# Fixed PSUM banks, a later rotary step and an early copy of the output in the retention stage; one add moved from GpSimd to VectorE in the w_o stage

## The chip, the cores and the metric

One Trainium2 chip. The kernel runs as one program on all 8 cores, with no exchange between them. Core 2b+h computes half h (2048 tokens) of sequence b. The metric is the device time in microseconds of the slowest core.

## The reference, cut to what matters

One layer: adaLN-modulated RMSNorm, one wide projection, a retention branch and a gated convolution branch, merged, projected by w_o, added to the residual; then a squared-ReLU MLP and a final norm. The change touches the retention and the step that comes after w_o.

```python
u = _rmsnorm(h, norm1_w) * (1.0 + sc1) + sh1
q, k, v, og, cb, cc, cx, ga, gb = split(u @ w_in)
qh = _rotary(q, positions)                     # 4 heads x 128
kh = _rotary(k, positions) * 128 ** -0.5
ret = _head_groupnorm(_retention(qh, kh, vh), ret_gn_w)   # vh: 4 heads x 256
# _retention, chunk by chunk: scores = qh kh^T * decay; o = scores v + (qh * q_dec) state
#                             state = chunk_dec * state + (kh * k_dec)^T v
# _head_groupnorm: per token and head (o - mean) * rsqrt(var + EPS), times a weight
y_ret = (silu(og) * ret) @ w_ret_out
merged = sigmoid(ga) * y_ret + sigmoid(gb) * y_conv
h = h + g1 * (merged @ w_o)
u2 = _rmsnorm(h, norm2_w) * (1.0 + sc2) + sh2
h = h + g2 * (square(relu(u2 @ w_ff1)) @ w_ff2)
return _rmsnorm(h, final_norm_w)
```

## The kernel before, in words

The program is a list of operations that Python writes out in order (`S.op`). Each engine runs its own part of that list strictly in order; an operation waits by semaphore for the last writer of what it reads and for the readers of what it overwrites. So the place of a call in the Python text is the place in every engine's queue. Weights stream through a ring of five 1 MB slots, loaded from GpSimd's queue when a slot is released.

The stages, one after the other: modulation vectors and rotary tables; the prefix state of the first half (`pre_*`); the norm of the 2048 main tokens into X; the convolution branch and its output projection (`phase_Y`); the retention stage; the output gate and `phase_Y` again; the w_o stage (`O_mm`, `O_T`); the MLP in two blocks of 1024 tokens.

The retention stage works on 16 tiles of 128 tokens. For tile t: `R_A` projects q, k, v0, v1 (8 matmuls of 128x512 each, one PSUM bank each), then rotates q and k on VectorE with one add on GpSimd each (`rotary`, L447 to L454, into the shared buffers scr[5] and scr[6]), multiplies by the decays (L656, L661) and copies v to SBUF on ScalarE (L666, L667). `R_B` transposes q and k (copy L679), `R_C` makes the scores and multiplies by the mask (L687), `R_D` makes the output o (8 matmuls) and the state increment (4 matmuls), updates the state (L707, bf16 copy L710), takes mean and variance of o per head (L714 to L720, the power on GpSimd at L718), normalizes o from PSUM into SBUF (L726) and multiplies by the group norm weight on GpSimd (L729). `R_E` transposes that result into Y (L735). The loop runs one tile ahead with the projections:

```python
        R_A(0)
        for i in range(16):
            if i + 1 < 16: R_A(i + 1)
            R_B(i)
            if i >= 1: R_E(i - 1)
            R_C(i)
            R_D(i)
```

Six PSUM banks (`pa`) are handed out in turn by `nbank()`; a tile of this stage takes nine (four in `R_A`, one in `R_C`, four in `R_D`). Two more (`pt`) hold transposes.

In the w_o stage, `O_mm(t)` makes 16 matmuls into two banks, multiplies by the gate (L790, two halves, into the shared buffer scr[5]), adds the residual on GpSimd (L793), stores it from ScalarE's DMA queue, and calls `norm_mod`: sum of squares on ScalarE (L402), a small step on VectorE (L404), the power on GpSimd (L407), scaling on VectorE (L417), adding the shift on GpSimd (L420). `O_T(t)` transposes the result two tiles later.

Of the kernel before, what the change touches and what calls it, by code (L numbers as in the profile page):

```python
# [142 lines left out]
def build_program(dumps=(), stop_after=None):  # L143
# [35 lines left out]
    with ExitStack() as es:  # L179
# [58 lines left out]
        def SH(i, h):  # L238
            return ("scr", i, h)
# [170 lines left out]

        def norm_mod(xt_ap, xkeys):
            r_ap, rkey = norm_stats(xt_ap, xkeys)
            ti = 3 + ctr["tmp"] % 2
            ctr["tmp"] += 1
            xi = ctr["xs"] % 3
            ctr["xs"] += 1
            S.op("dve", lambda e: e.scalar_tensor_tensor(out=scr[ti][:, :], in0=xt_ap, scalar=r_ap, in1=S_t,  # L417
                                                         op0=ALU.mult, op1=ALU.mult),
                 reads=list(xkeys) + [rkey, ("AR", 2)], writes=SK(ti))
            S.op("pool", lambda e: e.tensor_tensor(out=xs_b[xi], in0=scr[ti][:, :], in1=B_t, op=ALU.add),  # L420
                 reads=SK(ti) + [("AR", 3)], writes=[("xs", xi)])
            return xi
# [225 lines left out]
        def R_A(t):  # L648
            p2 = t % 2
            bq, bk, bv0, bv1 = nbank(), nbank(), nbank(), nbank()  # L650
            for (slot, skey, b) in ((s_q, k_q, bq), (s_k, k_k, bk), (s_v0, k_v0, bv0), (s_v1, k_v1, bv1)):
                for k in R8:
                    mm(pa[b][:, :], ("pa", b), X[:, k, t * 128:(t + 1) * 128], [("X", k, t // 4)], slot[:, k, :], [skey], k == 0, k == 7)

            def decq(Rr, rkey):
                S.op("dve", lambda e: e.tensor_tensor(out=qh_b[p2].rearrange("p (h d) -> p h d", h=4),  # L656
                                                       in0=Rr.rearrange("p (h d) -> p h d", h=4), in1=qdec3, op=ALU.mult),
                     reads=[rkey, "qdec"], writes=[SH(3, p2)])

            def deck(Rr, rkey):  # L660
                S.op("dve", lambda e: e.tensor_tensor(out=kh_b[p2].rearrange("p (h d) -> p h d", h=4),  # L661
                                                       in0=Rr.rearrange("p (h d) -> p h d", h=4), in1=kdec3, op=ALU.mult),
                     reads=[rkey, "kdec"], writes=[SH(3, p2)])
            rotary(bq, t, decq)
            rotary(bk, t, deck)
            S.op("act", lambda e: e.copy(out=vt_b[p2][:, 0:512], in_=pa[bv0][:, :]), reads=[("pa", bv0)], writes=[("vt", p2)])  # L666
            S.op("act", lambda e: e.copy(out=vt_b[p2][:, 512:1024], in_=pa[bv1][:, :]), reads=[("pa", bv1)], writes=[("vt", p2)])  # L667

# [12 lines left out]
        def R_C(t):  # L681
            p2 = t % 2
            b = nbank()
            for h in range(4):
# [5 lines left out]
        def R_D(t):  # L690
            p2 = t % 2
            bo = [nbank(), nbank()]
            bd = [nbank(), nbank()]
            for h in range(4):
# [17 lines left out]
            for h in range(4):  # L712
                o_ap = pa[bo[h // 2]][:, (h % 2) * 256:(h % 2 + 1) * 256]
                S.op("dve", lambda e, h=h, o_ap=o_ap: e.bn_stats(out=bn6[:, p2, h, :], in_=o_ap), reads=[("pa", bo[h // 2])], writes=[("bn6", p2, h)])  # L714
                S.op("dve", lambda e, h=h: e.bn_aggr(out=mv[:, p2, h, :], in_=bn6[:, p2, h, :]), reads=[("bn6", p2, h)], writes=[("mv", p2)])
# [66 lines left out]
        def O_mm(t):  # L782
# [164 lines left out]
```

How the kernel before makes its waits and increments, by code:

```python
            def run_engine(e, eng):  # L95
                seen = {}
                for o in self.ops[e]:
                    need = {}
                    for d in o.deps:
                        if d.dma_key is not None:
                            key, val = ("d", d.dma_key), d.dma_count
                        else:
                            if not needs_sem(d, o):
                                continue
                            key, val = ("e", d.eng), d.count
                        if val > need.get(key, 0):
                            need[key] = val
                    for key, val in need.items():
                        if seen.get(key, 0) >= val:
                            continue
                        seen[key] = val
                        eng.wait_ge(dsem[key[1]] if key[0] == "d" else esem[key[1]], val)
                    ins = o.fn(eng)
                    if o.dma_key is not None:
                        ins.then_inc(dsem[o.dma_key], 16)
                    elif o.signal:
                        ins.then_inc(esem[e], 1)
                if e == "sp":
                    for o in final_ops:
                        eng.wait_ge(dsem[o.dma_key], o.dma_count)
```

## Time and profile before

| what | value |
|---|---|
| timed runs | 1831.27, 1946.53, 1996.59 us (median 1946.53) |
| profiled execution | 1837.68 us |
| its span, slowest core (core 3) | 1836.0 us |
| spans of all cores | 1806.7 to 1836.0 us |
| busy share: PE, DVE, ACT, POOL | 74%, 29%, 23%, 33% |
| retention stage | about 310 us, from 636 to 946 us |
| w_o stage, tiles only | from 1165 to 1313 us |

All durations are from the one profiled execution, whose time is 1.7 us above its span. Its time stands 0.35% above the fastest of the three runs and 5.6% below their median. PE is TensorE, DVE VectorE, ACT ScalarE, POOL GpSimd; L454 is line 454 of the kernel. A group of instructions in the trace carries the line, the tiles written and read, the number of instructions, and what ended the idle time before it.

### The profile page before, as it was taken

What the parts mean: (1) busy time and instruction counts of PE and PEld (TensorE: products, weight loads), DVE (VectorE), ACT (ScalarE), POOL (GpSimd) and SP (SyncE); (2) the same over time, 40 slices, a digit from 0 to 9 for tenths busy, and PEclk for the clock granted to TensorE, in tenths of its full rate; (3) what the DMA queues carried; (4) which work ended last, traced back from release to release, by engine and by line L of the source; (5) the groups of instructions that cost most, each with busy time, mean ns of one, the idle gap of its engine ahead of it and who ended that gap; (6) DMA issues with size and microseconds to landing.
All of it is one profiled execution on the core that took longest, in us unless ns stands there. A gap on an engine that the chain in (4) does not pass through costs nothing.

```text
span 1836.0 us, 19893 instructions; the slowest of 8 cores (1806.7 to 1836.0 us)
## 1 busy us (share of the span) xinstructions
PE 1354.4 (74%) x6432; PEld 624.5 (34%) x6432; DVE 525.4 (29%) x1030; ACT 427.1 (23%) x700; POOL 614.1 (33%) x521
## 2 busy tenths in 40 slices
PE   3078714697999866666559995556599969799966
PEld 0033312343444333333324442222244424244422
DVE  5145534653522244444410121132100002100112
ACT  0043333221221133333333110022233001233001
POOL 1054454000000032323246332356576213466122
PEclk8589955898999988888869997788799979899988
DMA  9821182005053300000044026933585373865353
GB/s 142 152 70 58 47 160 70 6 1 69 1 69 47 46 1 1 1 0 1 1 52 74 13 46 113 203 115 123 119 137 83 86 126 119 150 103 78 83 123 118
DMA packets 91877, 138.00 MB, mean 75 GB/s; under 512 B 4608, under 2 KB 75264, under 8 KB 91776
## 3 DMA queue, kind: packets, MB, share of 16 engines
q0 software_dynamic: 71760, 72.36, 28.1%
q1 hardware_dynamic: 15408, 47.59, 8.3%
q10 hardware_dynamic: 4608, 16.78, 2.4%
q8 instruction: 54, 0.88, 0.2%
q14 instruction: 47, 0.39, 0.1%
HBM read 192.29 MB, written 16.78 MB: 114 GB/s over the span
## 4 chain that ended last, share of the span: by engine, by line
PE 51%; DMA 15%; DVE 12%; POOL 11%; issue 7%; ACT 3%; DVEq 0%; ACTq 0%; POOLq 0%; SPq 0%
PE pa L306 50%; POOL xsT L420 4%; DMA y<-scr 3%; DMA ring<-w_ff 3%; DVE scr L417 3%; DMA scr<-b_ada_rep 3%; DMA ring<-w_o 2%; POOL scr L454 2%; DMA ring<-w_in 2%; POOL rstd L407 2%; ACT scr L726 2%; ACT scr L402 1%; POOL scr L793 1%; DVE scr L871 1%; DVE bn L714 1%
## 5 line engine op out<-in xcount | busy, mean ns | idle before, releaser
L306 PE MATMUL pa<-X,ring 128*128 128x512 bf16 x2560 | 578.3, 385 | 38.3 <-ACT scr L568 13.9
L306 PEld LDWEIGHTS pa<-X,ring 128*128 128x128 bf16 x2560 | 253.3, 99 | 351.3 <-issue 58.9
L306 PE MATMUL pa<-ring,Z 128*128 128x512 bf16 x1152 | 288.6, 409 | 23.0 <-DMA ring<-w_o 12.5
L428 PE MATMUL pt<-ident_s,xsT 128*128 128x128 bf16 x512 | 51.3, 261 | 227.2 <-POOL xsT L420 207.1
L402 ACT ACTIVATE scr<-scr 128x1024 f32<-128x1024 f32 x64 | 67.7, 1058 | 484.1 <-POOL scr L866 169.1
L306 PEld LDWEIGHTS pa<-ring,Z 128*128 128x128 bf16 x1152 | 118.7, 104 | 176.1 <-issue 64.4
L306 PE MATMUL pa<-ring,X 128*128 128x512 bf16 x512 | 139.2, 434 | 43.8 <-ACT scr L726 20.3
L420 POOL TENSOR_TENSOR xsT<-scr,AR 128x1024 bf16<-128x1024 f32 x48 | 112.6, 2345 | 76.1 <-DVE scr L417 68.2
L306 PE MATMUL pa<-ring,Y 128*128 128x512 bf16 x512 | 120.5, 389 | 22.1 <-DMA ring<-w_ff 22.1
L858 DVE TENSOR_TENSOR scr<-pa,G_t 128x512 f32<-128x512 f32 x32 | 22.1, 689 | 372.0 <-PE pa L306 372.0
L428 PEld LDWEIGHTS pt<-ident_s,xsT 128*128 128x128 bf16 x512 | 39.6, 116 | 243.5 <-issue 243.2
L306 PE MATMUL pa<-Y,ring 128*128 128x512 bf16 x512 | 120.9, 379 | 0.0
L841 ACT ACTIVATE scr<-pa 128x512 f32<-128x512 f32 x128 | 76.2, 597 | 156.6 <-PE pa L306 93.9
L306 PEld LDWEIGHTS pa<-ring,X 128*128 128x128 bf16 x512 | 56.0, 111 | 123.8 <-issue 82.1
L245 POOL DMA_DIRECT2D ring<-w_in x19 | 17.2, 908 | 240.4 <-PE pa L306 240.4
L407 POOL TENSOR_TENSOR rstd<-var,mhalf 128x1 f32<-128x1 f32 x64 | 35.1, 549 | 176.2 <-DVE var L404 136.6
L454 POOL TENSOR_TENSOR scr<-scr 128x512 f32<-128x512 f32 x48 | 60.7, 1265 | 64.7 <-DVE scr L452 60.0
L844 POOL TENSOR_TENSOR Y<-scr 128x512 bf16<-128x512 f32 x64 | 66.0, 1041 | 44.1 <-ACT scr L841 42.5
L306 PEld LDWEIGHTS pa<-ring,Y 128*128 128x128 bf16 x512 | 51.0, 100 | 86.4 <-issue 29.1
L844 POOL TENSOR_TENSOR Z<-scr 128x512 bf16<-128x512 f32 x64 | 66.6, 1040 | 36.9 <-ACT scr L841 34.6
L613 ACT ACTIVATE scr<-pa 128x512 f32<-128x512 f32 x64 | 38.2, 597 | 174.7 <-PE pa L306 174.7
L417 DVE SCALAR_TENSOR_TENSOR scr<-scr,rstd,AR 128x1024 f32<-128x1024 f32 x48 | 61.7, 1285 | 50.7 <-POOL rstd L407 50.7
(102 smaller groups left out, 1222.8 us busy)
## 6 DMA issues: line engine op xcount, KB each, us to landing
ring<-w_ff POOLq DMA_DIRECT2D x32, 1024.0 KB, 13.7
ring<-w_in POOLq DMA_DIRECT2D x19, 1024.0 KB, 24.5
scr<-x_main SPq DMA_DIRECT2D x32, 512.0 KB, 3.6
scr<-h1s SPq DMA_DIRECT2D x32, 512.0 KB, 4.4
ring<-w_ada POOLq DMA_DIRECT2D x12, 1024.0 KB, 18.9
scr<-x_pre SPq DMA_DIRECT2D x16, 512.0 KB, 3.7
h1s<-scr ACTq DMA_DIRECT2D x16, 512.0 KB, 2.6
y<-scr ACTq DMA_DIRECT2D x16, 512.0 KB, 4.5
```

The lines of the kernel that those rows point to most:

```text
L306: S.op("pe", lambda e: e.matmul(out, lhsT, rhs, start=start, stop=stop), reads=list(lkeys) + list(rkeys), writes=[okey])
L402: S.op("act", lambda e: e.activation(out=scr[ti][:, :], in_=xt_ap, func=AF.Square, accum_out=ss[:, col:col + 1]), reads=xkeys, writes=SK(t ...
L407: S.op("pool", lambda e: e.tensor_tensor(out=rstd[:, col:col + 1], in0=var[:, col:col + 1], in1=mhalf[:, 0:1], op=ALU.pow), reads=[("var", ...
L417: S.op("dve", lambda e: e.scalar_tensor_tensor(out=scr[ti][:, :], in0=xt_ap, scalar=r_ap, in1=S_t, op0=ALU.mult, op1=ALU.mult), reads=list ...
L420: S.op("pool", lambda e: e.tensor_tensor(out=xs_b[xi], in0=scr[ti][:, :], in1=B_t, op=ALU.add), reads=SK(ti) + [("AR", 3)], writes=[("xs", ...
L428: S.op("pe", lambda e, k=k: e.transpose(pt[pi][:, k * 128:(k + 1) * 128], src_bf[:, k * 128:(k + 1) * 128], ident[:, :]), reads=[srckey, " ...
L454: S.op("pool", lambda e: e.tensor_tensor(out=Rr, in0=A, in1=Bq, op=ALU.add), reads=[SH(5, 0), SH(5, 1)], writes=[SH(6, 0)])
L613: S.op("act", lambda e, sg=sg, bg=bg: e.activation(out=sg, in_=pa[bg][:, :], func=AF.Sigmoid), reads=[("pa", bg)], writes=[SH(0, si)])
L726: S.op("act", lambda e, h=h, o_ap=o_ap: e.activation(out=on[:, h * 256:(h + 1) * 256], in_=o_ap, func=AF.Identity, scale=grs[:, p2, h:h + ...
L841: S.op("act", lambda e, r=r, b=b: e.activation(out=r, in_=pa[b][:, :], func=AF.Relu), reads=[("pa", b)], writes=[SH(6, ri)])
L844: S.op("pool", lambda e, r=r, dst=dst: e.tensor_tensor(out=dst, in0=r, in1=r, op=ALU.mult), reads=[SH(6, ri)], writes=hid_keys(f, [tb2]))
L858: S.op("dve", lambda e, b=b, tmpb=tmpb, n=n: e.tensor_tensor(out=tmpb, in0=pa[b][:, :], in1=G_t[:, n * 512:(n + 1) * 512], op=ALU.mult), r ...
```

## The change

It does five things.

1. The retention stage no longer takes banks in turn: q, k, v0, v1 always use banks 0 to 3, the scores bank 4, o banks 2 and 3, the state increment banks 5 and 4.
2. `R_A` keeps only the matmuls. A new function `R_A2` holds the copies of v (now ahead of the rotary steps) and the rotary steps with their decays.
3. `R_A2(i + 1)` is called after `R_C(i)`, where all of `R_A(i + 1)` came before `R_B(i)`.
4. After each pair of heads, ScalarE copies o from PSUM to SBUF (two copies of 128x512 for each tile); the statistics and the normalization then read SBUF, the latter in place.
5. In the w_o stage alone, the shift of `norm_mod` is added on VectorE and no longer on GpSimd.

```diff
-            S.op("pool", lambda e: e.tensor_tensor(out=xs_b[xi], in0=scr[ti][:, :], in1=B_t, op=ALU.add),
+            S.op(add_eng, lambda e: e.tensor_tensor(out=xs_b[xi], in0=scr[ti][:, :], in1=B_t, op=ALU.add),
                  reads=SK(ti) + [("AR", 3)], writes=[("xs", xi)])
...
         def R_A(t):
             p2 = t % 2
-            bq, bk, bv0, bv1 = nbank(), nbank(), nbank(), nbank()
-            for (slot, skey, b) in ((s_q, k_q, bq), (s_k, k_k, bk), (s_v0, k_v0, bv0), (s_v1, k_v1, bv1)):
+            for (slot, skey, b) in ((s_q, k_q, 0), (s_k, k_k, 1), (s_v0, k_v0, 2), (s_v1, k_v1, 3)):
                 for k in R8:
                     mm(pa[b][:, :], ("pa", b), X[:, k, t * 128:(t + 1) * 128], [("X", k, t // 4)], slot[:, k, :], [skey], k == 0, k == 7)
+        def R_A2(t):
...
-            rotary(bq, t, decq)
-            rotary(bk, t, deck)
-            S.op("act", lambda e: e.copy(out=vt_b[p2][:, 0:512], in_=pa[bv0][:, :]), reads=[("pa", bv0)], writes=[("vt", p2)])
-            S.op("act", lambda e: e.copy(out=vt_b[p2][:, 512:1024], in_=pa[bv1][:, :]), reads=[("pa", bv1)], writes=[("vt", p2)])
+            S.op("act", lambda e: e.copy(out=vt_b[p2][:, 0:512], in_=pa[2][:, :]), reads=[("pa", 2)], writes=[("vt", p2)])
+            S.op("act", lambda e: e.copy(out=vt_b[p2][:, 512:1024], in_=pa[3][:, :]), reads=[("pa", 3)], writes=[("vt", p2)])
+            rotary(0, t, decq)
+            rotary(1, t, deck)
...
         def R_C(t):
-            b = nbank()
+            b = 4
...
         def R_D(t):
-            bo = [nbank(), nbank()]
-            bd = [nbank(), nbank()]
+            bo = [2, 3]
+            bd = [5, 4]
+            on = scr[p2]
             for h in range(4):
...
+                if h % 2 == 1:
+                    hb = h // 2
+                    S.op("act", lambda e, hb=hb: e.copy(out=on[:, hb * 512:(hb + 1) * 512], in_=pa[bo[hb]][:, :]),
+                         reads=[("pa", bo[hb])], writes=[SH(p2, hb)])
...
-                S.op("dve", lambda e, h=h, o_ap=o_ap: e.bn_stats(out=bn6[:, p2, h, :], in_=o_ap), reads=[("pa", bo[h // 2])], writes=[("bn6", p2, h)])
+                S.op("dve", lambda e, h=h, o_sb=o_sb: e.bn_stats(out=bn6[:, p2, h, :], in_=o_sb), reads=[SH(p2, h // 2)], writes=[("bn6", p2, h)])
...
-                S.op("act", lambda e, h=h, o_ap=o_ap: e.activation(out=on[:, h * 256:(h + 1) * 256], in_=o_ap, func=AF.Identity,
+                S.op("act", lambda e, h=h, o_sb=o_sb: e.activation(out=o_sb, in_=o_sb, func=AF.Identity,
                                                                    scale=grs[:, p2, h:h + 1], bias=gnm[:, p2, h:h + 1]),
...
         R_A(0)
+        R_A2(0)
         for i in range(16):
             if i + 1 < 16:
                 R_A(i + 1)
...
             R_C(i)
+            if i + 1 < 16:
+                R_A2(i + 1)
             R_D(i)
...
-            pend[t] = norm_mod(scr[xi][:, :], SK(xi))
+            pend[t] = norm_mod(scr[xi][:, :], SK(xi), add_eng="dve")
```

## Rows read from the trace of the kernel before

**Rows 1.** Windows view, retention stage: each engine's busy us and count, PEclk, DMA share, GB/s.
```profile
636.00:946.00 310.00, 191.21 (x1000) 97.88 (x999) 132.08 (x360) 103.54 (x190) 92.06 (x64) 0.82 0.01 2
```

**Rows 2.** Timeline, one whole retention tile: start, us, engine, line, tiles, count, idle before.
```profile
746.11 1.42 DVE L707 SCALAR_TENSOR_TENSOR state<-state,pa 128x256 f32<-128x256 f32 x4 [2.09 <-PE pa L306]
...
751.75 2.33 ACT L726 ACTIVATE scr<-pa,gnm,grs 128x256 f32<-128x256 f32 x4 [3.68 <-DVE gnm L720]
...
754.23 2.34 POOL L729 TENSOR_TENSOR xsT<-scr,AR 128x1024 bf16<-128x1024 f32 x1 [2.83 <-ACT scr L726]
...
756.53 1.26 POOL L454 TENSOR_TENSOR scr<-scr 128x512 f32<-128x512 f32 x1
...
757.89 0.69 DVE L656 TENSOR_TENSOR scr<-scr,qdec_s 128x512 bf16<-128x512 f32 x1 [4.75 <-POOL scr L454]
...
758.50 0.68 DVE L447 TENSOR_TENSOR scr<-pa,AR 128x512 f32<-128x512 f32 x1
...
760.25 1.26 POOL L454 TENSOR_TENSOR scr<-scr 128x512 f32<-128x512 f32 x1 [2.46 <-DVE scr L452]
761.62 0.69 DVE L661 TENSOR_TENSOR scr<-scr,kdec_s 128x512 bf16<-128x512 f32 x1 [1.57 <-POOL scr L454]
762.23 0.68 DVE L687 TENSOR_TENSOR scr<-pa,mask_s 128x512 bf16<-128x512 f32 x1
...
765.45 1.42 DVE L707 SCALAR_TENSOR_TENSOR state<-state,pa 128x256 f32<-128x256 f32 x4 [2.54 <-PE pa L306]
```

**Rows 3.** Timeline, the same tile: sixteen projection matmuls in a row.
```profile
753.12 3.61 PE L306 MATMUL pa<-ring,X 128*128 128x512 bf16 x16 [2.35 <-ACT scr L726]
```

**Rows 4.** Timeline, first retention tile: mask multiply and first state update.
```profile
648.20 0.68 DVE L687 TENSOR_TENSOR scr<-pa,mask_s 128x512 bf16<-128x512 f32 x1
...
651.39 1.42 DVE L707 SCALAR_TENSOR_TENSOR state<-state,pa 128x256 f32<-128x256 f32 x4 [2.51 <-PE pa L306]
```

**Rows 5.** Timeline, last two retention tiles: state update, weighting, transposes, scores, mask.
```profile
918.79 1.41 DVE L707 SCALAR_TENSOR_TENSOR state<-state,pa 128x256 f32<-128x256 f32 x4 [2.54 <-PE pa L306]
...
927.25 2.34 POOL L729 TENSOR_TENSOR xsT<-scr,AR 128x1024 bf16<-128x1024 f32 x1 [2.89 <-ACT scr L726]
...
929.74 1.01 PE L428 MATMUL pt<-ident_s,xsT 128*128 128x128 bf16 x8 [9.78 <-POOL xsT L729]
...
930.55 0.63 PE L306 MATMUL pa<-scr 128*128 128x128 bf16 x4
...
931.29 0.69 DVE L687 TENSOR_TENSOR scr<-pa,mask_s 128x512 bf16<-128x512 f32 x1 [6.66 <-PE pa L306]
```

**Rows 6.** Groups by line and form, ScalarE: busy us, mean ns of one, idle before, releaser.
```profile
L726 ACT ACTIVATE scr<-pa,gnm,grs 128x256 f32<-128x256 f32 x64 | 34.3, 561 | 62.5 <-DVE gnm L720 59.5
...
L580 ACT ACTIVATE scr<-scr,convw_s 128x512 f32<-128x512 f32 x32 | 23.1, 722 | 65.9 <-DVE scr L578 65.9
...
L568 ACT COPY scr<-pa 128x512 f32<-128x512 f32 x32 | 18.7, 584 | 64.0 <-PE pa L306 64.0
...
L679 ACT COPY scr<-pt 128x1024 bf16<-128x1024 bf16 x16 | 16.3, 1017 | 0.0
...
L518 ACT CAST state_bf<-state 128x1024 bf16<-128x1024 f32 x1 | 1.0, 1044 | 5.3 <-DVE state L489 5.3
```

**Rows 7.** Timeline, one tile of the w_o stage on VectorE and GpSimd.
```profile
1205.34 2.35 POOL L793 TENSOR_TENSOR scr<-scr 128x1024 f32<-128x1024 f32 x1
...
1209.80 0.55 POOL L407 TENSOR_TENSOR rstd<-var,mhalf 128x1 f32<-128x1 f32 x1 [2.11 <-PE pa L306]
1210.45 1.28 DVE L417 SCALAR_TENSOR_TENSOR scr<-scr,rstd,AR 128x1024 f32<-128x1024 f32 x1 [0.80 <-POOL rstd L407]
1211.65 1.28 DVE L790 TENSOR_TENSOR scr<-pa,G_t 128x512 f32<-128x512 f32 x2
1211.94 2.34 POOL L420 TENSOR_TENSOR xsT<-scr,AR 128x1024 bf16<-128x1024 f32 x1 [1.59 <-DVE scr L417]
...
1214.24 2.34 POOL L793 TENSOR_TENSOR scr<-scr 128x1024 f32<-128x1024 f32 x1
```

More of the change, by code:

```diff
@@ L409, in norm_stats, with norm_mod @@
             return rstd[:, col:col + 1], ("rstd", col)
-        def norm_mod(xt_ap, xkeys):
+        def norm_mod(xt_ap, xkeys, add_eng="pool"):
             r_ap, rkey = norm_stats(xt_ap, xkeys)
@@ L649, in R_A @@
             p2 = t % 2
-            bq, bk, bv0, bv1 = nbank(), nbank(), nbank(), nbank()
-            for (slot, skey, b) in ((s_q, k_q, bq), (s_k, k_k, bk), (s_v0, k_v0, bv0), (s_v1, k_v1, bv1)):
+            for (slot, skey, b) in ((s_q, k_q, 0), (s_k, k_k, 1), (s_v0, k_v0, 2), (s_v1, k_v1, 3)):
                 for k in R8:
                     mm(pa[b][:, :], ("pa", b), X[:, k, t * 128:(t + 1) * 128], [("X", k, t // 4)], slot[:, k, :], [skey], k == 0, k == 7)
+        def R_A2(t):
+            p2 = t % 2
             def decq(Rr, rkey):
                 S.op("dve", lambda e: e.tensor_tensor(out=qh_b[p2].rearrange("p (h d) -> p h d", h=4),
-                                                       in0=Rr.rearrange("p (h d) -> p h d", h=4), in1=qdec3, op=ALU.mult),
+                                                      in0=Rr.rearrange("p (h d) -> p h d", h=4), in1=qdec3, op=ALU.mult),
                      reads=[rkey, "qdec"], writes=[SH(3, p2)])
@@ L661, in deck @@
                 S.op("dve", lambda e: e.tensor_tensor(out=kh_b[p2].rearrange("p (h d) -> p h d", h=4),
-                                                       in0=Rr.rearrange("p (h d) -> p h d", h=4), in1=kdec3, op=ALU.mult),
+                                                      in0=Rr.rearrange("p (h d) -> p h d", h=4), in1=kdec3, op=ALU.mult),
                      reads=[rkey, "kdec"], writes=[SH(3, p2)])
-            rotary(bq, t, decq)
-            rotary(bk, t, deck)
-            S.op("act", lambda e: e.copy(out=vt_b[p2][:, 0:512], in_=pa[bv0][:, :]), reads=[("pa", bv0)], writes=[("vt", p2)])
-            S.op("act", lambda e: e.copy(out=vt_b[p2][:, 512:1024], in_=pa[bv1][:, :]), reads=[("pa", bv1)], writes=[("vt", p2)])
+            S.op("act", lambda e: e.copy(out=vt_b[p2][:, 0:512], in_=pa[2][:, :]), reads=[("pa", 2)], writes=[("vt", p2)])
+            S.op("act", lambda e: e.copy(out=vt_b[p2][:, 512:1024], in_=pa[3][:, :]), reads=[("pa", 3)], writes=[("vt", p2)])
+            rotary(0, t, decq)
+            rotary(1, t, deck)
         def R_B(t):
@@ L712, in R_D @@
             for h in range(4):
-                o_ap = pa[bo[h // 2]][:, (h % 2) * 256:(h % 2 + 1) * 256]
-                S.op("dve", lambda e, h=h, o_ap=o_ap: e.bn_stats(out=bn6[:, p2, h, :], in_=o_ap), reads=[("pa", bo[h // 2])], writes=[("bn6", p2, h)])
+                o_sb = on[:, h * 256:(h + 1) * 256]
+                S.op("dve", lambda e, h=h, o_sb=o_sb: e.bn_stats(out=bn6[:, p2, h, :], in_=o_sb), reads=[SH(p2, h // 2)], writes=[("bn6", p2, h)])
                 S.op("dve", lambda e, h=h: e.bn_aggr(out=mv[:, p2, h, :], in_=bn6[:, p2, h, :]), reads=[("bn6", p2, h)], writes=[("mv", p2)])
@@ L722, in R_D @@
                  reads=[("mv", p2), ("grs", p2)], writes=[("gnm", p2)])
-            on = scr[p2]
             for h in range(4):
-                o_ap = pa[bo[h // 2]][:, (h % 2) * 256:(h % 2 + 1) * 256]
-                S.op("act", lambda e, h=h, o_ap=o_ap: e.activation(out=on[:, h * 256:(h + 1) * 256], in_=o_ap, func=AF.Identity,
+                o_sb = on[:, h * 256:(h + 1) * 256]
+                S.op("act", lambda e, h=h, o_sb=o_sb: e.activation(out=o_sb, in_=o_sb, func=AF.Identity,
                                                                    scale=grs[:, p2, h:h + 1], bias=gnm[:, p2, h:h + 1]),
-                     reads=[("pa", bo[h // 2]), ("grs", p2), ("gnm", p2)], writes=[SH(p2, h // 2)])
+                     reads=[SH(p2, h // 2), ("grs", p2), ("gnm", p2)], writes=[SH(p2, h // 2)])
             S.op("pool", lambda e: e.tensor_tensor(out=xs_b[p2], in0=on[:, :], in1=gnw, op=ALU.mult),
```

## The prediction, made before the changed kernel was run

> **What bounds the kernel now.** I read the chain of waits first, in order of time. Outside the two stages that the change touches it is almost all matmuls and weight loads, and no instruction there changes, so I looked at two stretches. The stage table gives the retention stage 310 us, of which PE is busy 191 at a granted clock of 0.82 [rows 1]: PE is not its limit. The timeline of one tile shows the limit, a closed ring of single steps, one engine at a time [rows 2]. From state update to state update it takes 765.45 - 746.11 = 19.34 us: 5.64 to the normalization (state, statistics, GpSimd's power), 2.48 to GpSimd's weighting, 2.30 until that lets GpSimd go on with the next tile's q add, 1.36 to the q decay, 0.61 to the k rotary, 1.75 to the k add, 1.37 to the k decay, 0.61 to the mask, and 3.22 from the mask over PE's output and increment matmuls to the next state update. These parts sum to 19.34. The q rotary's three VectorE steps are missing from it: in this code they stand behind the statistics, with nothing after them to wait for but GpSimd, and run while ScalarE normalizes and GpSimd weights. Over the 14 tiles from the first state update to the last but one [rows 4, 5] the mean is (918.79 - 651.39)/14 = 19.10 us, which I use as the ring of before.
>
> In the w_o stage the ring goes through GpSimd's queue [rows 7]: residual add to power 4.46, power to scaling 0.65, scaling to shift add 1.49, shift add to the next residual add 2.30; 8.90 us for a tile. The gate multiply (L790) runs beside the shift add.
>
> **The change, part by part: the retention order.** VectorE's queue for tile i is now: mask(i), q rotary(i+1), q decay, k rotary, k decay, state(i), statistics(i). VectorE is in order, and PE, which goes R_A, R_B, R_E(i-1), R_C(i), R_D, reaches the scores only after the transposes R_E, which want GpSimd's weighting. So the new ring is again one closed chain. From the mask(i), with the pitches of before: to the q rotary 0.61, q rotary to add 1.75 (as for k), add to q decay 1.36, to the k rotary 0.61, to the k add 1.75, to the k decay 1.37, to the state update 0.61 [rows 2]; the sum is 8.06. Then 5.64 to the normalization and 2.48 to the weighting [rows 2], 2.49 to the R_E transposes, 0.81 to the scores, 0.74 to the next mask [rows 5], where the last tile runs just this stretch. Together 20.22 us.
>
> What went out is the mask-to-state trip through PE (3.22, now 0.61 of queue after the k decay) and GpSimd's weighting ahead of the q add (2.30, no longer a link). What came in: the q rotary ahead of its add (0.61 + 1.75), and the way back through R_E, R_C and mask (2.49 + 0.81 + 0.74). PE's stay of 0.81 + 0.74 was measured after 9.78 us of idling at the lower clock (eight transposes in 1.01 us); at 2.4 GHz about half of it goes, which makes 19.5 the lower end.
>
> The output and increment matmuls are hidden: they wait for P and for the v copies, which sit in ScalarE's queue behind the R_E copy (1.02 us), so they start some 1.2 to 1.7 us after the mask begins and end by 4.4 us, while the state update wants them at 8.06. If that cover went, each us of lateness beyond 8.06 would be a us per tile.
>
> **Early copy of o.** Two more ScalarE copies of 0.58 us (L568) [rows 6] a tile, 1.2 us, done long before the statistics at about 9.4 us, so nothing on the chain. Normalizing from SBUF has no row. The nearest pair is the 1024-wide copies: 1017 ns from PSUM, 1044 from SBUF, so +0.03 us each. The far pair, 512 wide, differs by 138 ns (722 from SBUF, 584 from PSUM), but the first also carries a scale. A gain has no row in its favour, so the bounds are 0 and +0.14; I take the near pair, +0.03 x 4 = +0.12 a tile; the upper end is +0.55. The statistics read SBUF too: two VectorE multiplies of the same shape, one from PSUM, one from SBUF, take 0.68 and 0.69 [rows 2], so I take 0 and +-0.04 a tile for the four.
>
> The Trainium skill (VectorE: DVE Perf Modes, the section on the TRN2 errata) gives VectorE a fixed 58 cycles from SBUF and 120 from PSUM, so by it each statistics step would be 62 cycles or 0.065 us shorter, an estimate of 0.26 us a tile and 3.6 us in all off the sum. The pair in rows 2 shows no such difference for a two-input step; for the one-input step no run yet shows it.
>
> **Sum for the retention.** The ring is 20.22 + 0.12 = 20.34 against 19.10: +1.24 for 14 tiles, +17.4 us. Bounds: 19.5 gives +6, 20.8 (with +0.55) gives +24. The start adds once: before, the rotary of tile 1 lay beside its own matmuls, and mask to state took 651.39 - 648.20 = 3.19 [rows 4]; now the rotary stands between, 8.06: +4.9. The last tile has no next one to rotate and keeps its path.
>
> **Fixed banks.** Bank 0 is free when the q rotary(i+1) has read it, 2.2 us after the mask begins; bank 1 at about 6.0; banks 2 and 3 when o is copied, by 4.5. Sixteen projection matmuls take 3.61 us at the higher clock [rows 3], so 32 end 11 to 18 us after the mask, at 2.4 or 1.2 GHz, before R_E's data at 18.67. Cost nothing, unless that cover fails (second rival).
>
> **The shift add on VectorE.** Its shape is that of the scaling, 1.28 us [rows 7]. GpSimd's 2.34 leaves the ring, but the next tile's gate multiply now queues behind the add, and GpSimd's residual add waits for both halves of it. New ring: 4.46 + 0.65, scaling to add 1.38 (1.28 plus the 0.10 that GpSimd's end at 757.79 to VectorE's start at 757.89 shows for a wait [rows 2]), add to gate 1.20, gate 1.28, and 0.21 to GpSimd: 9.18 us. Against 8.90: +0.28 for 15 tiles, +4.2; the last tile is 1.2 shorter. I take +3, between 0 and +4. The residual loads on SP and the h1s stores on ScalarE keep their places; GpSimd, left idle, has nothing else to do.
>
> **Total.** 17.4 + 4.9 + 3 = +25 us on the profiled 1837.7: 1863. Own range of this case: 6 + 4.9 + 0 = +11 to 24 + 4.9 + 4.2 = +33, so 1849 to 1871. The base is 0.35% above the fastest run shown and 5.6% below their median; the forecast is for an execution like the profiled one. Two per cent, 37 us, is about what a measurement of this kernel can tell from no change.
>
> **Rivals.** First, the split overlaps more than I see: the ring doesn't close through the weighting and R_E but through ScalarE's queue. After the normalization (13.70 after the mask) ScalarE needs 2.33 for its four steps and 1.02 for the copy of q and k [rows 2, 6], then 0.15 to PE and 0.74 to the mask: 17.9, so -1.2 x 14 + 4.9 + 3 = -9, about 1829. For it speaks that R_C reads nothing of tile i-1's weighting; against it that R_E stands ahead of R_C in PE's queue. More than 2% faster would need a ring under 16, that is, the rotary beside the statistics, and one in-order VectorE queue excludes that.
>
> Second, slower: PE becomes the bound. With four fixed banks the projections of a tile can't start before its predecessor is rotated. If the clock stays at 1.2 GHz through them (the stage's 0.82 says that it does for a part), PE's own ring counts: output and increment from 1.2 to 1.7 after the mask, 12 matmuls of 256 columns at 0.23 (3.61/16, as half the columns at half the clock; 2.7 in all), 32 projections 14.4 (four times 3.61), R_B's eight transposes 0.9, R_E 0.81, R_C 0.74: 20.8 to 21.3. It decides from the point where the projections take over 14 us. Then +1.7 to +2.2 x 14 + 4.9 + 3 = +32 to +39, 1869 to 1877; with the dear normalization on top up to 1884. For it: the PE queue has little spare at that clock. Against: once a run of matmuls is under way, these rows go at 3.61 for sixteen, the higher clock.
>
> Third, the change does nothing for the stage: the PE clock stays high, the statistics become cheaper, the ring is 19.1 to 19.4, and only the start and the w_o stage count: 1841 to 1848.
>
> **How the numbers follow.** Forecast 0.57; PE-bound 0.22, of which 0.16 lies above 2%; nothing in the ring 0.12; the overlap 0.07, nearly all within 2%; something unseen 0.02. The range leaves out most of the overlap case and the top of the PE-bound one: 1838 to 1882. Faster by over 2%: 0.05; within: 0.77; slower: 0.18.
>
> **What would show it.** In the changed trace: the state updates 20.3 us apart; the first of them 8 us behind its mask; VectorE idle for 6 to 7 us ahead of each mask, put down to PE; PE idle ahead of R_E, put down to the weighting; the shift add at 1.28 us with the gate multiply right behind it and residual adds 9.2 apart. I am wrong if R_C doesn't wait for R_E, if PE has no idle time ahead of R_E, or if SBUF-fed statistics and normalization differ by more than 0.1 us a step.

## The result, and the profile after

The changed kernel takes 1867.4 us (median of ten runs) where the kernel before takes 1838.5 (median of ten on the same chip): a ratio of 1.016, 95% interval 1.014 to 1.018, or +30 us. The median of 1946.53 shown ahead of the prediction came from three runs, two of which took 6% and 9% longer than the third; the ratios here leave such slow runs out. The profiled execution is 1870.9 us with a span of 1868.9 on core 7.

The windows view of the retention stage of the changed kernel, same columns as [rows 1]:

```profile
636.00:970.00 334.00, 188.03 (x992) 102.79 (x992) 131.63 (x360) 123.81 (x222) 89.29 (x61) 0.74 0.02 3
```

From the first mask multiply to the last copy of `R_E` the stage takes 324 us where it took 299, and in these windows PE is no busier (188 us against 191); the granted clock fell from 0.82 to 0.74. One whole tile of the changed kernel in the timeline, the counterpart of [rows 2]:

```profile
774.16 0.69 DVE L689 TENSOR_TENSOR scr<-pa,mask_s 128x512 bf16<-128x512 f32 x1 [6.85 <-PE pa L306]
...
774.77 0.68 DVE L447 TENSOR_TENSOR scr<-pa,AR 128x512 f32<-128x512 f32 x1
...
776.46 1.26 POOL L454 TENSOR_TENSOR scr<-scr 128x512 f32<-128x512 f32 x1 [3.99 <-DVE scr L452]
...
777.82 0.69 DVE L658 TENSOR_TENSOR scr<-scr,qdec_s 128x512 bf16<-128x512 f32 x1 [1.51 <-POOL scr L454]
777.88 7.59 PE L306 MATMUL pa<-ring,X 128*128 128x512 bf16 x32
...
780.12 1.27 POOL L454 TENSOR_TENSOR scr<-scr 128x512 f32<-128x512 f32 x1 [2.40 <-DVE scr L452]
781.49 0.69 DVE L663 TENSOR_TENSOR scr<-scr,kdec_s 128x512 bf16<-128x512 f32 x1 [1.51 <-POOL scr L454]
782.10 1.40 DVE L714 SCALAR_TENSOR_TENSOR state<-state,pa 128x256 f32<-128x256 f32 x4
...
787.86 2.48 ACT L732 ACTIVATE scr<-scr,gnm,grs 128x256 f32<-128x256 f32 x4 [3.86 <-DVE gnm L727]
...
790.54 2.34 POOL L735 TENSOR_TENSOR xsT<-scr,AR 128x1024 bf16<-128x1024 f32 x1 [3.15 <-ACT scr L732]
...
793.03 1.01 PE L428 MATMUL pt<-ident_s,xsT 128*128 128x128 bf16 x8 [7.12 <-POOL xsT L735]
...
793.84 0.63 PE L306 MATMUL pa<-scr 128*128 128x128 bf16 x4
...
794.57 0.69 DVE L689 TENSOR_TENSOR scr<-pa,mask_s 128x512 bf16<-128x512 f32 x1 [6.92 <-PE pa L306]
```

This is the closed chain of the prediction, link for link: mask, both rotaries, state update 7.94 after the mask, normalization 5.76 later, weighting 2.68 later, transposes, scores and the next mask 4.03 later. The 32 projections end at 785.47, 11.3 after the mask, and PE then idles until the weighting is done. Where the waits of PE and of VectorE's mask multiply went, from 660 to 940 us (us in total, times, longest):

```profile
PE pt L428 <- POOL xsT L735: 98.9, 14, 7.2
PE pa L306 <- DVE scr L447: 12.9, 9, 1.5
PE pa L306 <- ACT vt L666: 6.7, 5, 1.4
```

```profile
L689 DVE TENSOR_TENSOR scr<-pa,mask_s x14: 690/692/692, 671.8 to 938.1; 128x512 bf16<-128x512 f32 x14
its engine sat idle before it (us, times) until:
  PE pa L306: 96.3, 14
```

First tile and last but one in the timeline of the changed kernel, against [rows 4, 5]:

```profile
651.21 0.69 DVE L689 TENSOR_TENSOR scr<-pa,mask_s 128x512 bf16<-128x512 f32 x1 [18.99 <-PE pa L306]
...
659.27 1.41 DVE L714 SCALAR_TENSOR_TENSOR state<-state,pa 128x256 f32<-128x256 f32 x4
...
946.14 1.41 DVE L714 SCALAR_TENSOR_TENSOR state<-state,pa 128x256 f32<-128x256 f32 x4
```

Mask to first state update is 8.06; the ring is (946.14 - 659.27)/14 = 20.49 us against 19.10 (20.49 to 20.50 on the eight cores, against 18.93 to 19.17). The groups by line of the steps that changed their source (busy us, mean ns of one, idle before), against [rows 6]; the statistics from PSUM took 406 ns before:

```profile
L732 ACT ACTIVATE scr<-scr,gnm,grs 128x256 f32<-128x256 f32 x52 | 29.8, 596 | 52.4 <-DVE gnm L727 50.0
L721 DVE BATCH_NORM_STATS2 bn<-scr 128x6 f32<-128x256 f32 x56 | 22.9, 409 | 0.0
...
L705 ACT COPY scr<-pa 128x512 f32<-128x512 f32 x26 | 15.2, 586 | 12.0 <-PE pa L306 12.0
```

One tile of the w_o stage in the timeline of the changed kernel, against [rows 7]:

```profile
1235.25 2.34 POOL L802 TENSOR_TENSOR scr<-scr 128x1024 f32<-128x1024 f32 x1 [4.12 <-DVE scr L799]
...
1239.70 0.55 POOL L407 TENSOR_TENSOR rstd<-var,mhalf 128x1 f32<-128x1 f32 x1 [2.11 <-DVE var L404]
...
1240.35 1.29 DVE L417 SCALAR_TENSOR_TENSOR scr<-scr,rstd,AR 128x1024 f32<-128x1024 f32 x1 [0.80 <-POOL rstd L407]
1241.74 1.23 DVE L420 TENSOR_TENSOR xsT<-scr,AR 128x1024 bf16<-128x1024 f32 x1
...
1242.88 1.28 DVE L799 TENSOR_TENSOR scr<-pa,G_t 128x512 f32<-128x512 f32 x2
...
1244.31 2.34 POOL L802 TENSOR_TENSOR scr<-scr 128x1024 f32<-128x1024 f32 x1 [4.06 <-DVE scr L799]
```

The gate multiply (L799) stands right behind the shift add (L420), and the residual add waits for it. From the first residual add (1198.62) to the last (1335.49) is 136.87, 9.12 a tile; the same stretch before is 132.6, 8.84 a tile. From the last residual add to the end of its shift add it takes 7.7 us where it took 8.9.

So the 30 us lie where the change is: 14 x 1.39 = 19.5 in the ring, 4.9 at its start, 0.4 in the last tile, 4.2 in the w_o stage less 1.3 in its last tile: 27.7. The 2 us left are within what cores differ by outside the two stages: the first mask multiply, which comes before any changed work, starts between 631 and 648 us on the eight cores of before, between 637 and 651 on those of the changed kernel.

### The profile page after: what moved, and what is told of

Its sections match the earlier page's. It is cut to its first block, busy times and chain, and to the rows that moved or that the text cites. A ratio compares the mean times of both kernels' runs of the same rounds, so it can differ in the third digit from the quotient of the medians.

```text
span 1868.9 us, 19918 instructions; the slowest of 8 cores (1842.9 to 1868.9 us)
## 1 busy us (share of the span) xinstructions
PE 1359.7 (73%) x6432; PEld 632.0 (34%) x6432; DVE 544.3 (29%) x1046; ACT 447.7 (24%) x732; POOL 577.7 (31%) x505
## 4 chain that ended last, share of the span: by engine, by line
PE 49%; DMA 15%; DVE 14%; POOL 11%; issue 6%; ACT 4%; DVEq 1%; ACTq 0%; POOLq 0%; SPq 0%
PE pa L306 47%; DMA y<-scr 3%; DVE scr L417 3%; DMA ring<-w_ff 3%; POOL xsT L420 3%; DMA scr<-b_ada_rep 3%; DMA ring<-w_o 2%; POOL xsT L735 2%; ACT scr L732 2%; DMA ring<-w_in 2%; POOL rstd L407 2%; PE pt L428 2%; POOL scr L454 2%; ACT scr L402 1%; POOL scr L802 1%
## 5 line engine op out<-in xcount | busy, mean ns | idle before, releaser
L306 PE MATMUL pa<-ring,Z 128*128 128x512 bf16 x1152 | 298.9, 420 | 21.3 <-DMA ring<-w_o 13.6
L428 PE MATMUL pt<-ident_s,xsT 128*128 128x128 bf16 x512 | 57.4, 281 | 320.1 <-POOL xsT L420 138.9
L428 PEld LDWEIGHTS pt<-ident_s,xsT 128*128 128x128 bf16 x512 | 43.8, 125 | 338.2 <-issue 338.0
L306 PE MATMUL pa<-ring,X 128*128 128x512 bf16 x512 | 123.5, 401 | 10.5 <-DMA ring<-w_in 10.0
L420 POOL TENSOR_TENSOR xsT<-scr,AR 128x1024 bf16<-128x1024 f32 x32 | 75.1, 2347 | 51.6 <-DVE scr L417 46.8
```

Of the source, the lines that this page charges most:

```text
L306: S.op("pe", lambda e: e.matmul(out, lhsT, rhs, start=start, stop=stop), reads=list(lkeys) + list(rkeys), writes=[okey])
L420: S.op(add_eng, lambda e: e.tensor_tensor(out=xs_b[xi], in0=scr[ti][:, :], in1=B_t, op=ALU.add), reads=SK(ti) + [("AR", 3)], writes=[("xs" ...
L428: S.op("pe", lambda e, k=k: e.transpose(pt[pi][:, k * 128:(k + 1) * 128], src_bf[:, k * 128:(k + 1) * 128], ident[:, :]), reads=[srckey, " ...
```

## The experiments

My theory: the whole loss is the order. With rotary(i+1) behind the mask of tile i, and R_E ahead of R_C on PE, rotary, statistics, normalization, weighting, transposes and scores form one chain in which nothing overlaps. Rivals: PE at the lower clock under fixed banks, or dearer steps from SBUF, and in the w_o stage no effect at all. In the table each ring is split into its four links, means of 14 tiles, from the timeline of the slowest core of each run (us):

| kernel | mask to state | state to normalization | to weighting | to next mask | ring |
|---|---|---|---|---|---|
| before | 2.95 | 5.67 | 2.49 | 7.99 | 19.10 |
| changed | 8.05 | 5.75 | 2.64 | 4.06 | 20.49 |
| rotary in its old place (3) | 3.27 | 5.80 | 2.66 | 7.99 | 19.72 |
| early copy alone (4) | 3.27 | 5.79 | 2.64 | 7.98 | 19.69 |
| scores first (5) | 8.06 | 5.76 | 2.63 | 1.53 | 17.99 |
| banks in turn (6) | 8.05 | 5.73 | 2.63 | 3.60 | 20.01 |
| no early copy (7) | 8.07 | 5.71 | 2.49 | 6.97 | 23.24 |

**1. The moved add alone.** The kernel before with one edit:

```diff
-            pend[t] = norm_mod(scr[xi][:, :], SK(xi))
+            pend[t] = norm_mod(scr[xi][:, :], SK(xi), add_eng="dve")
```

> The kernel before with one edit: in the w_o stage the shift is added on VectorE. Theory (the ring goes through the queues, and the gate multiply of the next tile stands behind the moved add): residual adds 9.1 us apart against 8.84, +4 us over 15 tiles, the last tile 1.2 us shorter, +3 us in all, ratio 1.0016; the retention stage as before, 19.1 us a tile. Rival (GpSimd's time bounds that stage, so 2.34 us less on it shortens a tile): residual adds under 8 us apart, 10 us or more less in all, ratio 0.994.

Measured: ratio 1.002 (0.999 to 1.004). Residual adds are 9.11 apart against 8.84, +4.1 us over 15 tiles less the shorter last one. In the time this can't be told from nothing; in the trace the mechanism is plain: GpSimd gives 2.34 us away, and VectorE's in-order queue puts the add ahead of the gate multiply for which GpSimd then waits.

**2. The retention part alone.** The changed kernel with the add back on GpSimd:

```diff
-            pend[t] = norm_mod(scr[xi][:, :], SK(xi), add_eng="dve")
+            pend[t] = norm_mod(scr[xi][:, :], SK(xi))
```

> The changed kernel with the shift add back on GpSimd: the retention part of the change alone. Theory: the ring stays at 20.5 us a tile and the first state update 8.06 us behind its mask, the w_o stage is back at 8.84 us a tile; +25 us on before, ratio 1.0135. Rival (the moved add costs more than its stage shows, by what it does to the stages behind it): ratio under 1.010.

Measured: ratio 1.017 (1.013 to 1.022), ring 20.50, mask to first state 8.07, residual adds 8.92 apart, where I expected the 8.84 of before. Nearly the whole loss is the retention part. Runs 3, 5, 6, 7 and 8 start from this kernel.

**3. The rotary back in its old place**, fixed banks and early copy kept:

```diff
                 R_A(i + 1)
+                R_A2(i + 1)
...
-            if i + 1 < 16:
-                R_A2(i + 1)
             R_D(i)
```

> The retention part alone, with the v copies and the rotary step called right behind the projections again, so that they stand ahead of the mask in VectorE's queue; fixed banks, early copy and v copies first all stay. Theory (the place of the rotary step in VectorE's queue is the whole cost): the ring is that of before plus the dearer normalization, 19.25 us a tile, the first state update 3.2 us behind its mask, ratio 1.000 to 1.002. Rival (the fixed banks or the early copy cost): 20.4 us a tile or more, ratio 1.012.

Measured: ratio 1.007 (1.005 to 1.010), ring 19.72, mask to first state 3.2. The place of the rotary is more than half of the loss, as the theory has it, but I expected 19.25: half a us per tile comes from the banks or the copy. I took the banks for it, and made run 4.

**4. The early copy alone**: the kernel before, banks in turn and rotary in its old place, but o copied to SBUF as soon as it is made:

```diff
+                if h % 2 == 1:
+                    hb = h // 2
+                    S.op("act", lambda e, hb=hb: e.copy(out=on[:, hb * 512:(hb + 1) * 512], in_=pa[bo[hb]][:, :]),
+                         reads=[("pa", bo[hb])], writes=[SH(p2, hb)])
...
-                S.op("dve", lambda e, h=h, o_ap=o_ap: e.bn_stats(out=bn6[:, p2, h, :], in_=o_ap), ...
+                S.op("dve", lambda e, h=h, o_sb=o_sb: e.bn_stats(out=bn6[:, p2, h, :], in_=o_sb), ...
...
```

> The kernel before with the early copy of o alone (statistics and normalization from SBUF; banks in turn, rotary in its old place, shift add on GpSimd). It takes apart the half us per tile by which the run with the rotary in its old place but fixed banks (ring 19.72) lay above 19.10 + 0.12. Theory (the fixed banks cost it, because PE ends the projections early, idles, and does the output and increment matmuls at the lower clock): ring 19.25, mask to first state 3.2, ratio 1.001 to 1.003. Rival (the early copy costs it, as two more steps in ScalarE's queue and a dearer normalization): ring 19.7, ratio 1.006 to 1.008.

Measured: ratio 1.006 (1.004 to 1.008), ring 19.69. The rival held and my reading of run 3 fell: with the rotary in its old place the fixed banks cost 0.03 us, the copy 0.59. The table splits that: 0.15 for the normalization, 0.12 ahead of it, and 0.32 between mask and state, where no changed instruction lies. PE's waits in this stretch (660 to 930 us), first the kernel before, then run 4:

```profile
PE pa L306 <- DVE scr L687: 47.8, 14, 4.2
PE pa L306 <- ACT scr L726: 20.3, 8, 3.2
```

```profile
PE pa L306 <- DVE scr L693: 74.8, 14, 5.5
PE pt L428 <- POOL xsT L739: 34.0, 14, 3.4
```

Before, PE's projections had to wait for banks until the normalization (L726) had read o. The copy frees them, PE is done earlier, and idles up to 5.5 us ahead of the output matmuls instead of up to 4.2. Those matmuls lie on the ring, and now find the lower clock. In the fourteen tiles between the first and the last, the 256-column ones follow each other at 0.21 us (1.2 GHz) in every tile of run 4, and the link from mask to state takes 3.2 to 3.3 us. In the kernel before six of the fourteen, with PE idle for 2.4 to 2.5 us ahead of them, begin at 0.11 (2.4 GHz) and take 2.3 to 2.8 us; the other eight, with 4.0 to 4.2 us of idling, take 3.2 to 3.3 as in run 4. By group (busy us, mean ns), before and run 4:

```profile
L306 PE MATMUL pa<-vt,scr 128*128 128x256 bf16 x112 | 33.4, 383 | 47.8 <-DVE scr L687 47.8
```

```profile
L306 PE MATMUL pa<-vt,scr 128*128 128x256 bf16 x112 | 37.7, 414 | 74.8 <-DVE scr L693 74.8
```

The granted clock of the stage is 0.75 in run 4 against 0.82. Taking a wait away from PE made PE's later work, which is on the path, slower.

**5. Scores ahead of the output transposes**: only the order of two calls, rotary late as in the change.

```diff
-            if i >= 1:
-                R_E(i - 1)
             R_C(i)
+            if i >= 1:
+                R_E(i - 1)
```

> The retention part alone, with the scores of a tile ahead of the output transposes of the tile before it in PE's queue (R_C before R_E). Theory (the ring closes through GpSimd's weighting and R_E only because R_E stands ahead of R_C): it now closes through ScalarE's queue, 13.7 from mask to normalization, 2.4 to the copy of q and k, 1.1 to the scores, 0.74 to the mask: 17.9 us a tile, 1.2 less than before for 14 tiles, 4.9 more at the start, ratio 0.993. Rival (PE at its lower clock is the bound): 20 us a tile or more, ratio 1.010 or above.

Measured: ratio 0.9975 (0.9953 to 0.9997), ring 17.99. The scores no longer wait for the weighting; what the mask waits for now is PE, and PE waits for ScalarE's copy of q and k behind the normalization (660 to 900 us):

```profile
PE pa L306 <- ACT scr L681: 37.9, 13, 5.5
PE pa L306 <- ACT vt L666: 23.1, 13, 1.8
```

That is my first rival's ring, 17.9. So the late rotary was worth something, once R_C isn't chained to R_E: 2.5 us a tile off run 2, and 1.1 a tile, some 15 us in all, off the kernel before, 5 us of which are lost again at the start. The time fell by less than these 10 us, by 1 to 9, where I expected 0.993 (13 us); the w_o stage gives 1 of them back (residual adds 8.91 apart, as in run 2), and where the others went isn't shown.

**6. Banks in turn again**, the late rotary and the copy kept:

```diff
-            for (slot, skey, b) in ((s_q, k_q, 0), (s_k, k_k, 1), (s_v0, k_v0, 2), (s_v1, k_v1, 3)):
+            bq, bk, bv0, bv1 = bk4[t] = [nbank() for _ in range(4)]
+            for (slot, skey, b) in ((s_q, k_q, bq), (s_k, k_k, bk), (s_v0, k_v0, bv0), (s_v1, k_v1, bv1)):
...
```

> The retention part alone, with the six banks handed out in turn as before. The increment of a tile then falls on the bank of the next tile's k, free only when the k rotary has read it, 6.0 us after the mask, and the next projections stand behind it in PE's queue. Theory (banks lie under the ring): increment done at 7.3, before the state update wants it at 8.06; projections start at 7.3 and, with PE's clock rising in their run, end by 18: 20.5 us a tile as with fixed banks. Rival (PE is the bound as soon as its projections start late; at 1.2 GHz they end 21.7 after the mask): 22 us a tile or more.

Measured in one run: 1857.1, ring 20.01. The only link that moved is the last, 3.60 instead of 4.06. PE's waits from 660 to 930 us:

```profile
PE pa L306 <- DVE scr L452: 42.3, 26, 2.7
PE pt L428 <- POOL xsT L739: 40.2, 13, 3.7
```

With banks in turn PE waits for the rotary in the middle of the tile, has 3.7 us of idle time at most ahead of the transposes instead of 7.2, and in nine of fifteen tiles the link takes 3.42 to 3.55. There the transposes follow each other at 0.055 us, in every tile of the changed kernel at 0.100; a transpose takes 238 ns in the mean, 305 in the changed kernel. So with the late rotary the fixed banks are no gain; they cost 0.5 us a tile (0.3 to 0.6 on the eight cores, whose rings are 19.93 to 20.21), through the same clock as in run 4. It is one run; the ring shows it, the time alone could not.

**7. Without the early copy**, late rotary and fixed banks kept; statistics and normalization read PSUM:

```diff
-                if h % 2 == 1:
-                    hb = h // 2
-                    S.op("act", lambda e, hb=hb: e.copy(out=on[:, hb * 512:(hb + 1) * 512], in_=pa[bo[hb]][:, :]),
-                         reads=[("pa", bo[hb])], writes=[SH(p2, hb)])
...
-                o_sb = on[:, h * 256:(h + 1) * 256]
+                o_sb = pa[bo[h // 2]][:, (h % 2) * 256:(h % 2 + 1) * 256]
...
```

> The retention part alone without the early copy of o: statistics and normalization read PSUM banks 2 and 3 as before. Theory (the fixed banks need the early copy): v0 and v1 of the tile after next can't be projected before the normalization has read o, 14.9 and 16.1 us after the mask; then 16 matmuls (3.6 at 2.4 GHz, 7.2 at 1.2), the transposes, the scores and the mask: 20.3 to 24.5 us a tile, 23.5 as PE comes out of an idle stretch, some 40 us more than with the copy. Rival (the early copy does nothing): 20.4 us a tile, and the normalization 0.15 us shorter.

Measured in one run: 1903.4, ring 23.24. PE's waits from 660 to 940 us:

```profile
PE pa L306 <- ACT scr L729: 86.0, 12, 7.5
```

v0 and v1 wait for banks 2 and 3 until o is normalized (L729), and transposes and scores come behind them. So the copy is what the fixed banks need, and is worth 2.7 us a tile there. The link from normalization to weighting is 2.49 again: the 0.15 is the SBUF source of the normalization.

**8. The norm of tile i-1 one tile later.** The chain says what a better order must do: take normalization and weighting out of the ring altogether. Here ScalarE's normalization comes behind the next tile's v copies, GpSimd's weighting behind its rotary adds, `R_E` two tiles late behind the scores, and v0 and v1 are projected behind `R_B` and `R_C`:

```diff
+            if t >= 2:
+                R_N1(t - 2)
             rotary(0, t, decq)
             rotary(1, t, deck)
+            if t >= 2:
+                R_N2(t - 2)
...
-            if i >= 1:
-                R_E(i - 1)
...
             R_C(i)
...
+            if i >= 2:
+                R_E(i - 2)
...
```

`R_N1` holds the normalization with the step that feeds it, `R_N2` the weighting.

> The retention part alone, with the end of a tile moved one tile later in every queue: the normalization of tile i-1 stands behind the mask and the v copies of tile i, GpSimd's weighting behind the adds of the rotary step, R_E two tiles late and behind the scores; PE makes q and k, transposes, v0, scores, v1. Theory (19 to 20 us a tile were the order of the queues, not the work): the ring shrinks to mask, rotary 8.1, state and statistics 4.1, 12.6 us a tile at PE's higher clock, up to 20 if PE stays at 1.2 GHz; I expect 13.5, 80 us less in that stage than before, ratio 0.96. Rival (VectorE's, ScalarE's and GpSimd's own time or contention between them bounds the stage): 17 us a tile or more, ratio above 0.985.

Measured: ratio 0.969 (0.964 to 0.974), ring 15.02 where I expected 13.5. Timeline of run 8 on VectorE and GpSimd:

```profile
754.83 2.34 POOL L747 TENSOR_TENSOR xsT<-scr,AR 128x1024 bf16<-128x1024 f32 x1
754.98 2.74 DVE L663 TENSOR_TENSOR scr<-scr,kdec_s 128x512 bf16<-128x512 f32 x1 [1.58 <-POOL scr L454]
757.65 1.40 DVE L718 SCALAR_TENSOR_TENSOR state<-state,pa 128x256 f32<-128x256 f32 x4
```

The k decay, 0.69 us in every tile of the kernels before and changed and in the first two of this one, where no weighting stands beside it, takes 2.74 here and in the thirteen others, and ends 0.55 us after the weighting that began just ahead of it. The decay reads two operands from SBUF. This rule is in the Trainium skill (SBUF — State Buffer, the section "Who interferes with whom"): a VectorE instruction with two SBUF inputs contends with a GpSimd instruction that reads SBUF, one with at most one SBUF input, outside the modes that use both ports, doesn't. The trace agrees as to the decay, and run 10 puts it to the test.

**9. The same in the w_o stage**, on top of run 8: sum of squares, power, scaling and shift of tile t are issued around the residual add of tile t+1, with the shift on VectorE. In this kernel the shifted rows of one tile in 16 are overwritten before they are transposed; no step is left out.

```diff
+            if t >= 1:
+                st[t - 1] = norm_stats(scr[(xi - 1) % 3][:, :], SK((xi - 1) % 3))
             S.op("pool", lambda e: e.tensor_tensor(out=scr[xi][:, :], in0=tmpb[:, :], in1=scr[xi][:, :], op=ALU.add),
...
+            if t >= 1:
+                pend[t - 1] = O_N(t - 1, (xi - 1) % 3)
...
```

`norm_stats` holds the sum of squares and the power, `O_N` the scaling and the shift.

> The one before, and in the w_o stage too the norm of a tile stands one tile later: sum of squares and power of tile t-1 ahead of the residual add of tile t, scaling and shift (on VectorE, as in the change) behind it. Theory: residual adds 5.1 us apart against 8.84 (4.46 to the power, 0.6 to the next add), 55 us less than in the run with the retention part alone. Rival (a VectorE step with two SBUF inputs and a GpSimd step that reads SBUF exclude each other, as the Trainium skill's page SBUF, State Buffer, Who interferes with whom has it): scaling and shift wait for the residual add to end, 7.1 us apart, 26 us less.

Measured: ratio 0.949 (0.944 to 0.955), ring of the w_o stage 6.56. The scaling has two SBUF operands too, now lies beside the residual add, and takes 3.29 us instead of 1.28, as the rival has it; that of the last tile, with no residual add beside it, takes 1.28. The ring lies between the theory's 5.1 and the rival's 7.1.

**10. The weighting behind the k decay**, on top of run 8:

```diff
-                 reads=SK(p2) + [("AR", 2)], writes=[("xs", p2)])
+                 reads=SK(p2) + [("AR", 2), SH(3, p2)], writes=[("xs", p2)])
```

> The kernel with the norm one tile later, and one wait more: GpSimd's weighting of the old tile starts only behind the k decay, so that it runs beside the state update and the statistics, which read one operand from SBUF each, and not beside the k decay, which reads two. Theory (a VectorE step with two SBUF operands and a GpSimd step wait for each other; a VectorE step with one SBUF operand doesn't): the k decay takes 0.69 us again instead of 2.74, the weighting hides, the power wants GpSimd only some 4 us later; ring 15.0 - 2.05 = 13.0 us, mask of the first tile to last state update 232 - 14 x 2.05 = 203, time about 1787 - 29 = 1758, ratio 0.953. Rival 1 (any VectorE step beside GpSimd's reading is slowed): the state update or the statistics lengthen by about 2 us instead, ring 15, ratio 0.97. Rival 2 (the k decay was slow for another reason, such as its output's buffer): the decay stays at 2.7 us and the weighting now comes behind it, ring 15 or more.

Measured: ratio 0.955 (0.952 to 0.957), ring 13.01. Timeline of run 10:

```profile
756.96 0.69 DVE L663 TENSOR_TENSOR scr<-scr,kdec_s 128x512 bf16<-128x512 f32 x1 [1.57 <-POOL scr L454]
757.57 1.41 DVE L718 SCALAR_TENSOR_TENSOR state<-state,pa 128x256 f32<-128x256 f32 x4
...
757.80 2.37 POOL L747 TENSOR_TENSOR xsT<-scr,AR 128x1024 bf16<-128x1024 f32 x1 [0.94 <-DVE scr L663]
```

One wait more, and 2.0 us a tile less: the decay is back at 0.69, and the state update and the statistics, with one SBUF operand each, keep their times (1.41 for four, 0.42 and 0.39) beside the weighting. Both rivals are out.

**11. Both stages**: run 10 with the edit of run 9, mended so that no row is overwritten.

> The kernel before this one and in the w_o stage the norm of a tile issued one tile later too, the shift add on VectorE. Theory: retention ring 13.0 as there; w_o ring 6.6 us, with the scaling at 3.29 us beside GpSimd's residual add (the run with the norm later in both stages showed 6.56), against 8.84 before: 15 x 2.28 = 34 us more off than the kernel before this one gives. Time about 1758 - 34 = 1724, ratio 0.935. Rival: the w_o stage is then limited by loading and storing its tiles, and the 34 us come back as waits for the residual loads: ratio 0.95.

Measured: ratio 0.937 (0.933 to 0.942); 1718.7 us, 119 less than the kernel before beside it, and the fastest version tried. Rings 13.01 and 6.6. The w_o stage of run 11 in the timeline:

```profile
1129.94 2.34 POOL L841 TENSOR_TENSOR scr<-scr 128x1024 f32<-128x1024 f32 x1
1130.08 3.29 DVE L821 SCALAR_TENSOR_TENSOR scr<-scr,rstd,AR 128x1024 f32<-128x1024 f32 x1 [0.80 <-POOL rstd L407]
...
1133.47 1.23 DVE L824 TENSOR_TENSOR xsT<-scr,AR 128x1024 bf16<-128x1024 f32 x1
...
1134.62 1.28 DVE L836 TENSOR_TENSOR scr<-pa,G_t 128x512 f32<-128x512 f32 x2
```

The scaling still waits out the residual add. No order without that was tried.

## Why the prediction was right in its chain and short in its size

The mechanism was the one predicted, and the sum, +25 us, came out as +30. Two steps of the prediction failed. In the sum it is the ring, put at 20.34 us a tile and measured at 20.49 (first point). For the chances it is the sentence that a measurement can't tell two per cent from no change (last point but one): the slowdown of 1.6% was measured to 0.2%.

- **The ring, "20.22 + 0.12 = 20.34 against 19.10: +1.24 for 14 tiles, +17.4 us".** This term was mis-sized: 20.49, +1.39, +19.5. Mask to state was put at 8.06 and is 8.05; weighting to mask at 4.04 and is 4.06; the weighting comes 2.64 after the normalization starts, not 2.60. What was short is state update to normalization: I took 5.64 from one tile, where the mean of before was 5.67, and it is 5.75. In the mean of the tiles the step that feeds the normalization starts as before, 5.39 us behind the state update; the normalization follows it by 0.35 us where it followed by 0.28. In run 7, with the same order of steps but o read from PSUM, it follows by 0.31, so some 0.04 of these 0.07 go with the SBUF source; where the rest comes from the runs don't say.
- **"PE's stay of 0.81 + 0.74 was measured after 9.78 us of idling at the lower clock".** The clock stayed there: the eight transposes take 1.01 us in the changed kernel as well, so it did not come near the lower end of 19.5. Run 6 shows the branch that I left open: with less idling ahead of them the link is 3.4 to 3.6.
- **The start, +4.9**: 8.06 instead of 3.19, exactly so (8.05 to 8.07 on the eight cores, where it was 2.74 to 3.23).
- **"The output and increment matmuls are hidden"**: they run from 1.2 to 3.9 us after the mask, the state update comes at 7.9.
- **Normalizing from SBUF, +0.03 each**: 596 against 561 ns, +0.035. **Statistics, 0**: 409 against 406. By the table in the Trainium skill (VectorE: DVE Perf Modes, the section on the TRN2 errata) they would be 65 ns shorter from SBUF, an estimate. The trace doesn't agree: they are 3 ns longer, and the measurement decides for this step.
- **Fixed banks, "Cost nothing, unless that cover fails"**: the cover held (projections end 11.3 after the mask, where I had 11 to 18), but I looked only for lateness. Early is dear as well: run 6 puts it at 0.5 us a tile, as the transposes on the ring then run at the lower of the two granted clocks. It doesn't change the sum, since I had taken those at the lower clock.
- **Early copy, "nothing on the chain"**: true of its own 1.2 us, and run 7 shows that without it the banks would cost 2.7 a tile. On the kernel before it costs 0.59 (run 4), half of it by the same clock.
- **The w_o stage, 9.18 against 8.90**: 9.12 against 8.84, +4.2 as worked out; I had taken +3 with the end, and with 1.3 off the last tile it is +2.9. The 0.21 us up to GpSimd, for which the prediction names no row, are 0.15 (1244.16 to 1244.31).
- **"Two per cent, 37 us, is about what a measurement of this kernel can tell from no change."** This step failed for the chances; the prediction names no row for it. Ten runs of each kernel told 0.2%, so +1.6% is a slowdown that is measured, while I had put the forecast of +1.4% among the cases that are no change to the eye.
- **The rivals.** PE never became the bound (it idles 7.1 us a tile). The chain through ScalarE's queue is real, but only once R_C stands ahead of R_E (run 5): the reason I gave against it, R_E's place in PE's queue, was the deciding one. And "the rotary beside the statistics" isn't the only way below 16: run 8 gets there by taking the norm out of the ring.

## What to carry to other kernels

When a step moves in an in-order program, write out the new closed chain, queue neighbours included (R_E ahead of R_C was 2.5 us a tile), and ask which links must lie in it at all: work whose result the next tile doesn't read can be issued a tile later. With that, the transposes behind the scores and one wait more, in the retention stage alone, the kernel takes 4.5% less time (run 10), where the change of that stage lost 1.7% (run 2). Look also at what the moved work then runs beside: a VectorE step with two SBUF operands took 2.0 us longer here beside a GpSimd step of 2.34, and one added wait was cheaper. And a buffer freed earlier is no gain by itself: PE then idled longer ahead of the path's short bursts and did them at the lower clock (runs 4 and 6).

## What the runs showed of the hardware that I had not expected

- A VectorE step with two SBUF operands that starts beside a GpSimd step of 2.34 us ends only after it: 0.69 became 2.74 us, 1.28 became 3.29, while the GpSimd step kept its 2.34. The profile counts the blocked time as the VectorE step's own busy time, with no wait against it, so it shows as a longer duration of one line only.
- The same 256-column matmul is listed at 0.27 or 0.42 us in neighbouring tiles of the kernel before, with PE idle for 2.5 us ahead of the first and 4.2 ahead of the second; the stage's granted clock goes from 0.93 (run 10) to 0.74 (the changed kernel).
